# Query, output and memory projections as weight tiles times turned activations, in a hybrid decoder layer on eight cores

## The edit

All of `w_in`'s query chunks, `w_out`, `w_q` and `w_o` (32 chunks) become `DIRECT`. Their products have 128 x 64 weight tiles as stationary operand and 66 activation columns as moving operand, two tiles side by side in the array's columns. The result has features on the partitions, so the turning of queries, of the residual `h`, of `qx` and of `ox` goes away, `h` is kept turned (`h_t`), and the norms are summed by matmuls with ones. The memory's values and the cross probabilities are kept as float32. `w_h2` and `w_l2` (four pairs of rounded slots) go away, and eight chunk buffers `more_h` and two `more_x` come in; chunks are cut four at a time, between the memory's value units. `w_out`'s two displaced chunks go back into plain order, and the openings of buffers are set anew.

```diff
-DIRECT = {kq_chunk("Q", 0, j) for j in range(KT // 2)} | {kq_chunk("Q", 1, j) for j in (2, 3)} | \
-         {WO0, WO0 + 2, WQ0 + 5} | {UP0 + 8 * b + 4 + kk for b in range(NBLK - 1) for kk in range(4)} | \
-         set(range(DN0, NW))
+CUT_CHUNKS = sorted({kq_chunk("K", g, p) for g in range(2) for p in range(NPAIR)} |
+                    {W_IN * g + 8 + i for g in range(2) for i in range(4)} | set(range(MEMK0, MEMV0)) |
+                    {memv_chunk(c) + i for c in range(4) for i in range(2)} |
+                    {UP0 + 8 * b + kk for b in range(NBLK) for kk in range(4)})
+DIRECT = set(range(NW)) - set(CUT_CHUNKS)
...
-    for c in (WO0 + 3, WO0 + 1):
-        order.remove(("w", c))
-        order.insert(order.index(("w", MEMV0 + 1)) + 1, ("w", c))
...
-HL_ALL = 8
-HL_MORE0 = WO0 + 1
-LEAD = 7
-OPENING = {("w", MEMV0): ("T", 4), ("w", WO0): ("K", 4), ("w", WO0 + 12): ("V", 2), ("w", WO0 + 14): ("S", 1), ("w", UP0 + 4): ("G", 2),
-           ("w", UP0 + 8): ("F", 2), ("w", UP0 + 13): ("M", 4), ("w", UP0 + 17): ("L", 1), ("w", UP0 + 18): ("P", 1)}
+OPENING = {("w", MEMV0 + 1): ("X", 2), ("w", WO0 + 1): ("T", 2), ("w", WO0 + 3): ("K", 4), ("w", WQ0 + 2): ("H", 8),
+           ("w", MEMV2 + 2): ("V", 2), ("w", XO0 + 4): ("S", 1), ("w", UP0 + 4): ("G", 2), ("w", UP0 + 8): ("F", 2),
+           ("w", UP0 + 16): ("M", 4)}
...
+                if RING[r] == FIRST_OF["X"]:
+                    sp.wait_ge(used, MEMK0)
                 if RING[r] == FIRST_OF["T"]:
                     sp.wait_ge(used, MEMK0)
                 if RING[r] == FIRST_OF["K"]:
                     sp.wait_ge(s_done, 10)
+                if RING[r] == FIRST_OF["H"]:
+                    sp.wait_ge(y_done, 2 * NPAIR)
...
-            def t_chunk(c, o, a_h, a_l, k0, first, end, a_f=y_f):
+            def two_tiles(o, w, a, start, stop):
+                for n in range(2):
+                    f = slice(n * HD, (n + 1) * HD)
+                    ins = nc.tensor.matmul(o[f, :], w[:, f], a, start=start, stop=stop)
+                return ins
+
+            def feature_rows(c, o, a, k0, first, last_k, w=TOK):
                 chunk_ready(pe, c)
+                wt = entry(RPOS[("w", c)]).rearrange("p (k n) -> p k n", n=512)
                 for j in range(2):
                     k = k0 + j
-                    last = mm3(o, a_h[:, k, :], a_l[:, k, :], wh[:, j, :], wl[:, j, :], k == first, k == end - 1)
+                    for f in range(4):
+                        ins = two_tiles(o[:, f * w:(f + 1) * w], wt[:, j, f * P:(f + 1) * P], a[:, k, 0:w],
+                                        k == first and f == 0, k == last_k and f == 3)
+                ins.then_inc(used, 1)
...
-            unit(("MV", 1, 0))
-            turn_h(0, h1_add, 3, YB, a1_turned)
-            unit(("MV", 1, 1))
-            turn_h(1, h1_add, 4, SC[0], a1_turned)
...
+            unit(("MV", 0, 1))
             for kk in range(4):
                 wq(0, kk)
-            for kk in range(2):
+            pe.wait_ge(sq1, 2)
+            for k in range(KT):
+                last = nc.tensor.matmul(YB[0:TOK, 140:141], sq[:, k, :], ones, start=k == 0, stop=k == KT - 1)
+            last.then_inc(h1_stat, 1)
+            unit(("MV", 1, 0))
+            for kk in range(4):
                 wq(1, kk)
-            wq(1, 2)
-            turn_q(0)
-            wq(1, 3)
-            pe.wait_ge(a1_lo, 2)
             xscores(0)
+            unit(("MV", 1, 1))
+            xscores(1)
...
             def h2_part(half):
-                dve.wait_ge(used, XO0 + (6, 8)[half])
-                t = h[0:TOK, half * 512:(half + 1) * 512]
-                nc.vector.tensor_tensor(t, PJ[half][0:TOK, :], t, ALU.add).then_inc(h2_add, 1)
+                dve.wait_ge(used, USED[XO0 + (5, 7)[half]])
+                t = half_of(h_t, half)
+                nc.vector.tensor_tensor(t, tiles((PT[1], YB)[half], 4, TOK), t, ALU.add).then_inc(h2_add, 1)
```

More of the change, by code:

```diff
@@ L166, in cut_slots @@
 def cut_slots():
-    chunks = [c for c in range(NW) if c not in DIRECT]
     slots, last = {}, {}
[L170 to L173, removed]
+    for i, c in enumerate(CUT_CHUNKS):
+        slots[c] = i % HL
+        last[c] = CUT_CHUNKS[i - HL] if i >= HL else None
     return slots, last
@@ L181 @@
 for _g in range(2):
-    UNITS += [("K", _g, p) for p in range(NPAIR)] + [("V", _g, 0, 0), ("QT", _g)]
+    UNITS += [("K", _g, p) for p in range(NPAIR)] + [("V", _g, 0, 0)]
     UNITS += [("V", _g, 0, i) for i in range(1, NT)] + [("V", _g, 1, i) for i in range(NT)]
@@ L234, in cut_after @@
         n = next_cut(c)
-        if n is not None and n < WO0:
+        if n is not None and n < MEMV1:
             cut_chunk(n)
@@ L285, in group @@
             ew.append(("QS", g))
+        ew.append(("QT", g))
+        if g:
             cut_after(c0 + 5)
@@ L338, in hymba_layer, with in_turn @@
         PJ, SC, PT, YB = bank[0:3], bank[3:5], bank[5:7], bank[7]
+        @contextmanager
+        def in_turn():
+            with ExitStack() as turn_ctx:
+                yield lambda name, shape, dt=F32: turn_ctx.enter_context(nc.sbuf_tensor(name, shape, dt))
         raw = sb("raw", [P, 6, CH])
-        w_h = sb("w_h", [P, HL, CH], F32R)
-        w_l = sb("w_l", [P, HL, CH], F32R)
+        w_h, w_l = sb("w_h", [P, HL, CH], F32R), sb("w_l", [P, HL, CH], F32R)
         vec = sb("vec", [P, 193])
@@ L382, in hymba_layer @@
         minima, sums, inv_s = sb("minima", [P, 16]), sb("sums", [P, 16]), sb("inv_s", [P, 16])
-        S_X, S_MEM, S_Y, S_H1, S_H2, S_FIN = range(6)
-        ss, ms, mh, rm = (sb(n, [P, 6, 8]) for n in ("ss", "ms", "mh", "rm"))
+        S_X, S_MEM, S_H1, S_H2, S_FIN = range(5)
+        ss, ms, mh, rm = (sb(n, [P, 5, 8]) for n in ("ss", "ms", "mh", "rm"))
         NEWTON = 3
[L386 to L397, removed]
+        rs = sb("rs", [P, 5, NEWTON + 1, 8])
+        halves = sb("halves", [P, 3])
+        r_x, r_g, r_dup = sb("r_x", [P, 1]), sb("r_g", [P, 1]), sb("r_dup", [P, 1])
         with in_turn() as sbt:
-            q_tok = sbt("q_tok", [P, GW])
+            q_f = sbt("q_f", [P, NPAIR, TOK])
             q_h, q_l = sbt("q_h", [P, NPAIR, P], F32R), sbt("q_l", [P, NPAIR, P], F32R)
@@ L495, in hymba_layer @@
[L495 to L498, removed]
+        h1_scaled, h1_add, a1_full, sq1, h1_stat = (sem(n) for n in (
+            "h1_scaled", "h1_add", "a1_full", "sq1", "h1_stat"))
+        rx_ready, qx_hi, qx_lo = (sem(n) for n in ("rx_ready", "qx_hi", "qx_lo"))
@@ new lines, in hymba_layer @@
+        xs_done, xmax_ready, nmax_ready, xp_exp, xinv, xp_norm, xp_turned, xp_put = (sem(n) for n in (
+            "xs_done", "xmax_ready", "nmax_ready", "xp_exp", "xinv", "xp_norm", "xp_turned", "xp_put"))
+        xv_done, ox_put = sem("xv_done"), sem("ox_put")
+        h2_add, a2_full, a2_hi, a2_lo, sq2, h2_stat, rg_ready, rdup_ready = (sem(n) for n in (
+            "h2_add", "a2_full", "a2_hi", "a2_lo", "sq2", "h2_stat", "rg_ready", "rdup_ready"))
+        g_scaled, u_scaled, g_turned, u_turned = (sem(n) for n in ("g_scaled", "u_scaled", "g_turned", "u_turned"))
@@ L499, in hymba_layer @@
+        g_kept, g_tap2, g_tap1, g_conv, g_silu = (sem(n) for n in (
+            "g_kept", "g_tap2", "g_tap1", "g_conv", "g_silu"))
         hid_ready = sem("hid_ready")
@@ L538, in entry @@
             views = [raw[:, n, :] for n in range(6)] + [more[:, n, :] for n in (6, 7)] + \
-                    [more_t[:, n, :] for n in range(4)] + \
-                    [more[:, n, :] for n in range(6)] + [flat(k_s)] + [more_f[:, n, :] for n in (0, 2, 1, 3)] + \
-                    [more_m[:, n, :] for n in range(4)] + [flat(lg), flat(pr)]
+                    [more_x[:, n, :] for n in range(2)] + [more_t[:, n, :] for n in range(2)] + \
+                    [more[:, n, :] for n in range(4)] + [more_h[:, n, :] for n in range(8)] + \
+                    [more[:, n, :] for n in (4, 5)] + [flat(k_s)] + [more_f[:, n, :] for n in (0, 2, 1, 3)] + \
+                    [more_m[:, n, :] for n in range(4)]
             return views[s]
@@ L608, in hymba_layer, with inv_rms_wide, over, tiles @@
         RMS_DONE = 3 + 2 * NEWTON
+        def inv_rms_wide(dve, signal, x, n, width, at):
+            m_s, m_h, r_m, r_0, r_1 = (at[:, n * i:n * (i + 1)] for i in range(5))
+            nc.vector.tensor_scalar(m_s, x, 1.0 / width, EPS, ALU.mult, ALU.add).then_inc(signal, 1)
+            nc.vector.tensor_scalar(m_h, x, -0.5 / width, -0.5 * EPS, ALU.mult, ALU.add).then_inc(signal, 1)
+            dve.wait_ge(signal, 2)
+            nc.vector.tensor_scalar(r_0.bitcast(I32), m_s.bitcast(I32), -0.5, float(0x5f3759df), ALU.mult, ALU.add)\
+              .then_inc(signal, 1)
+            dve.wait_ge(signal, 3)
+            for t in range(NEWTON):
+                nc.vector.tensor_tensor(r_m, r_0, r_0, ALU.mult).then_inc(signal, 1)
+                dve.wait_ge(signal, 4 + 3 * t)
+                nc.vector.tensor_tensor(r_m, r_m, m_h, ALU.mult).then_inc(signal, 1)
```

(132 more changed lines are left out.)

555 lines of the change are left out of this document (164 added, 391 removed).

## The computation

```python
# SEQ 512, D_MODEL 1024, MEM_LEN 256, 8 + 8 heads of 64, 4 cross heads of 256, D_FF 2816, all float32
def hybrid_mixer(a, w_in, b_forget, g_fox, g_moba, w_out):
    q_f, k_f, v_f, f_logit, q_m, k_m, v_m = jnp.split(a @ w_in, cuts, axis=-1)
    o_f = fox_attention(q_f, k_f, v_f, log_f)        # causal softmax with a forget gate
    o_m = moba_attention(q_m, k_m, v_m, slopes)      # causal, blocks of 256, ALiBi
    y = jnp.concatenate([rmsnorm(o_f, g_fox), rmsnorm(o_m, g_moba)], axis=-1)
    return y @ w_out
...
def memory_cross_attention(a, mem_n, w_q, w_kv, w_o):
    q = a @ w_q;  k, v = jnp.split(mem_n @ w_kv, 2, axis=-1)
    p = softmax(q k^T * CROSS_HEAD_DIM ** -0.5)      # per head
    return (p v) @ w_o
...
h = h + hybrid_mixer(rmsnorm(h, g_mix), ...)
h = h + memory_cross_attention(rmsnorm(h, g_cross), rmsnorm(mem, g_mem), ...)
h = h + conv_glu_ffn(rmsnorm(h, g_ffn), ...)         # w_up 1024 x 5632, 3 taps, w_down 2816 x 1024
return rmsnorm(h, g_final)
```

## Baseline

| | |
|---|---|
| time, two runs | 322.29 and 350.26 us |
| profiled execution: its own time | 321.75 us |
| profiled execution: span | 319.9 us, the slowest of 8 cores (315.2 to 319.9) |
| mean granted TensorE clock of the cores | 0.982 to 0.995 |
| TensorE matmul busy | 304.1 us (95%) |
| VectorE, ScalarE busy | 197.3 us (62%), 168.5 us (53%) |
| DMA | 76.33 MB, 239 GB/s on average |
| chain of waits | TensorE 77%, DMA 12%, VectorE 5%, ScalarE 2% |

### Its profile

One profiled execution on the slowest core, in us unless ns is written; L12 is line 12 of the kernel. 1 busy time (PEld: TensorE's weight loads), 2 busy tenths in 40 slices (PEclk: granted clock), 3 DMA queues, 4 the chain that ended last, 5 costly groups with the idle time before them and its releaser, 6 DMA issues.

```text
span 319.9 us, 5275 instructions; the slowest of 8 cores (315.2 to 319.9 us)
## 1 busy us (share of the span) xinstructions
PE 304.1 (95%) x1995; PEld 228.6 (71%) x1995; DVE 197.3 (62%) x398; ACT 168.5 (53%) x306; POOL 34.1 (11%) x53
## 2 busy tenths in 40 slices
PE   7997999999999999999999999999889999999971
PEld 5575389998877689999996685997446666656530
DVE  2725778755477747456769678876748768642025
ACT  3756455536553335245358573776649866832012
POOL 3005940010010104203300000000000000000000
PEclk9999799999999999999999999999999999999997
DMA  7999991532633290059997999999999999999931
GB/s 167 338 287 345 321 312 69 136 125 72 193 131 131 73 286 39 0 136 287 320 314 213 274 325 298 292 313 300 301 340 332 330 327 322 336 329 326 337 134 34
DMA packets 21574, 76.33 MB, mean 239 GB/s; under 512 B 2411, under 2 KB 2539, under 8 KB 21549
## 3 DMA queue, kind: packets, MB, share of 16 engines
q1 hardware_dynamic: 21469, 75.73, 74.9%
q0 software_dynamic: 80, 0.26, 0.3%
HBM read 75.72 MB, written 0.26 MB: 238 GB/s over the span
## 4 chain that ended last, share of the span: by engine, by line
PE 77%; DMA 12%; DVE 5%; ACT 2%; SPq 1%; issue 1%; ACTq 0%
PE bank L1525 20%; PE bank L1526 19%; PE bank L1527 19%; DMA more<-stream 6%; PE bank L1825 6%; PE bank L1558 5%; DMA h<-own 4%; PE bank L1569 3%; DVE w_l L561 2%; DMA raw<-stream 2%; PE bank L1631 2%; PE bank L1894 1%; PE bank L1600 1%; PE bank L1599 1%; ACT y_f L913 1%
## 5 line engine op out<-in xcount | busy, mean ns | idle before, releaser
L561 DVE TENSOR_TENSOR w_l<-raw,w_h 128x1024 fp32r<-128x1024 f32 x37 | 45.1, 1231 | 13.9 <-ACT w_h L555 13.9
L555 ACT ACTIVATE w_h<-raw 128x1024 fp32r<-128x1024 f32 x37 | 38.3, 1049 | 6.9 <-PE bank L1527 5.4
L1525 PE MATMUL bank<-w_h,a_l 128*66 128x512 f32 x94 | 38.7, 411 | 1.4 <-DVE a_l L1317 1.2
L1526 PE MATMUL bank<-w_l,a_h 128*66 128x512 f32 x94 | 36.9, 393 | 0.0
L1527 PE MATMUL bank<-w_h,a_h 128*66 128x512 f32 x94 | 36.9, 392 | 0.0
L1525 PE MATMUL bank<-w_h,x_l 128*128 128x256 f32 x128 | 36.7, 287 | 0.0
L1527 PE MATMUL bank<-w_h,x_h 128*128 128x256 f32 x128 | 36.0, 281 | 0.0
L1526 PE MATMUL bank<-w_l,x_h 128*128 128x256 f32 x128 | 35.9, 281 | 0.0
L561 DVE TENSOR_TENSOR w_l<-more,w_h 128x1024 fp32r<-128x1024 f32 x24 | 29.0, 1218 | 3.7 <-ACT w_h L555 3.7
L1525 PE MATMUL bank<-x_h,w_l 128*128 128x512 f32 x64 | 26.1, 408 | 0.7 <-DVE w_l L1109 0.7
L555 ACT ACTIVATE w_h<-more 128x1024 fp32r<-128x1024 f32 x24 | 24.8, 1052 | 1.9 <-PE bank L1527 1.9
(11 more groups left out here) (256 smaller groups left out, 657.3 us busy)
## 6 DMA issues: line engine op xcount, KB each, us to landing
raw<-stream SPq DMA_DIRECT2D x57, 512.0 KB, 10.3
more<-stream SPq DMA_DIRECT2D x47, 512.0 KB, 11.7
more_f<-stream SPq DMA_DIRECT2D x12, 512.0 KB, 13.6
more_m<-stream SPq DMA_DIRECT2D x10, 512.0 KB, 17.5
more_t<-stream SPq DMA_DIRECT2D x4, 512.0 KB, 7.4
k_s<-stream SPq DMA_DIRECT2D x4, 512.0 KB, 12.7
raw<-stream SPq DMA_DIRECT2D x6, 256.0 KB, 5.6
lg<-stream SPq DMA_DIRECT2D x3, 512.0 KB, 18.6
```

Source lines behind the costliest of these rows:

```text
L555: nc.scalar.activation(cut_slot(c)[0], entry(r), ACT.Copy).then_inc(rounded, 1)
L561: nc.vector.tensor_tensor(o_l, entry(r), o_h.bitcast(F32), ALU.subtract).then_inc(split, 1)
L1525: nc.tensor.matmul(o, sl, mh, start=start, stop=False)
L1526: nc.tensor.matmul(o, sh, ml, start=False, stop=False)
```

## On the chip

Run time went up by 2.6%.

| | before | after |
|---|---|---|
| time, median | 322.27 us | 330.65 us |
| ratio of the two, 95% interval | | 1.0257 (1.0211 to 1.0302): slower |
| profiled execution: time, span | 321.75, 319.9 us | 330.65, 328.8 us |
| spans of the 8 cores | 315.2 to 319.9 us | 318.8 to 328.8 us |
| granted TensorE clock of the cores | 0.982 to 0.995 | 0.956 to 0.983 |

The account below looks back on a forecast made before the run. It took TensorE to bound the kernel until the weight stream restarts after its pause at 120 to 136 us, then the stream. 322 us less 4.6 (earlier restart) and 3.4 (dip) gave 314 us, between 306 and 320.5.

Parts of the forecast that it names:

- With the turns of the queries the stream starts again 4.6 us earlier.: Ahead of the stream's pause at 120 to 136 us: eight cheaper chunks and dropped query turns (about 1 us) save 4.6 us.
- TensorE time counts only up to where the stream starts again; later, only stream time counts.: Whole kernel: TensorE savings shorten it only until the weight stream restarts after pausing at 120 to 136 us; then the stream does.
- the 8.0 forecast: The stream's end: earlier by 4.6 us from its earlier restart and 3.4 us from the dip in its rate.
- The dip that should mostly go (3.4 us): Behind the stream's pause: rates of 213 and 274 GB/s beside 310 cost some 3.4 us; eight more buffers should mostly remove it.
- The saving of the products: The 32 chunks on TensorE: 1.24 us each in the new form, from about 48 to 40 us in all.
- The 11 us of the forecast: TensorE time saved behind the stream's pause at 120 to 136 us: 11 us, said to give TensorE only slack.
- its own prices: TensorE time per chunk: 1.4 us for a cut chunk, 1.72 us for a float32 chunk, 1.24 us in the new form.
- The rival: At 140 to 200 us: buffers held longer stall the queue, the stream ends later, about 330 us; chance of slower 0.06.

Follow-up runs that it names:

- the repeat: The changed kernel with an edit to where the last value chunk is cut that left the order of work the same: 329.83 us, ratio 1.0263 to the kernel before.

## Looking back

### Why the prediction was wrong

- **The outcome.** Forecast were 314 us and a gain of 2.5%; measured were 330.65 us, 2.6% slower. The main cause of the loss is the order of steps in the in-order queues of ScalarE and VectorE, at two places: a late value chunk is rounded ahead of the second head group's queries, and three chunks are rounded ahead of scaling the first gates. With both mended the kernel took 318.05 us, 0.9932 of the kernel before (0.9902 to 0.9962), where it had been 1.0257: some 10 us. (That run also had at most five chunks in flight, which left the pauses told of below as they were; without that, one execution took 317.16 us with the kernel before at 319.89.) Late instruction fetches took a second part, about as large, out of what the change was to gain.
- **"With the turns of the queries the stream starts again 4.6 us earlier."** This step failed. The stream started again at 144.3 us where it had at 139.1, 5.2 us later, and the second head group's first values came at 134.8 us, and at 132.9 to 133.6 in three other runs with the same order of work up to there, where they had come at 130.0. The query chunks now hold their buffers until TensorE has used them. A value chunk that came into such a buffer could be issued only at 104.58 us and landed 5.37 us later, and its rounding stood in ScalarE's queue ahead of the last keys and of the queries. ScalarE waited 9.5 us for it, then TensorE 4.1 us for the queries, and its clock fell to the lower of its two levels, 1.2 GHz (granted clock 0.58 over 115 to 120 us). With the rounding moved behind the first value unit, the stretch from the last values of the first group to the first of the second took 26.1 instead of 30.7 to 31.9 us.
- **"TensorE time counts only up to where the stream starts again; later, only stream time counts."** This step failed too, and it failed on the kernel before. It rests on 19.91 us of waiting for a chunk at the end, and these are the time from the issue of one chunk to its landing: TensorE stood for that chunk 0.2 us, and for the last four that it stood for 2.3 us in all (0 to 2.3 us on the eight cores). The stream was full from 150 us on but for the dip, and TensorE was busy too; both ended the kernel nearly together. So a loss on TensorE beyond 2.3 us had to show, and the changed kernel had lost 7.0 us by its second up block (6.2 in the repeat). With both orders mended the other side shows: the stream's last packet landed at 300.8 us where it had at 309.1, 8.3 us earlier and near the 8.0 forecast, though it had started again no earlier than before (139.4 us), but TensorE did not stand once from 260 us on, and the time was only 4.6 us under that of the profiled execution before (317.16 for 321.75 us).
- **The dip that should mostly go (3.4 us).** It did not: the issuing queue stood 19.1 us at a stretch for TensorE, for 10.9 before, and the rate fell to 230 and 153 GB/s in two slices of 8.2 us, where it had fallen to 213 and 274 in two of 8.0. What the stream gained with both orders mended it gained in spite of it: by 150 us it had moved 28.6 MB, for 27.2 before.
- **The saving of the products.** The mechanism was right, and its size was understated: a chunk took 0.97 us, not 1.24. With both orders mended and at most three chunks in flight, which removed most of the pauses, the projections from the last values to the first up block took 71.7 us, against 83.5 before: 11.8 us saved. The 11 us of the forecast stand there without working: at its own prices the 24 chunks behind the pause go from 34.6 to 29.8 us, which is 4.8; at the measured 0.97 they go to 23.3, which is 11.3. That its figure came out near is luck. In the changed kernel the same stretch took 82.5 us.
- **What took it back.** The missing term is instructions. A chunk went from 12 (6 products and 6 weight loads) to 64 (32 records of each), and four chunks in a row use 256 in 3.9 us. Counted in the trace's records of TensorE's queue, its waits included, the first instruction behind a pause was number 3260, 3516, 3772 or 4796, the same on each core that paused there, and multiples of 256 apart. The median pauses are 2.9 us near 190 and 3.7 us near 230 us, and the clock is at its lower level for 3.4 to 6.8 us behind most of them. The instruction queue moved one packet of 16 KB for each 256 of these instructions (23 for 5948). On all eight cores the packets of the two larger pauses started when TensorE had 1 to 9 instructions left ahead of the boundary, took 1.0 to 1.7 us, and TensorE went on 0.9 to 1.6 us after their end; in the kernel before, counted the same way, no packet started with fewer than 150 left. The pause at 190 us went from all cores when the DMA engines idled (share 0.01 for 1.00) with TensorE's instructions unchanged, its packet then starting with 187 to 257 left; and it went when the instructions were halved. In the kernel before, 256 instructions last 10 to 27.5 us (by the packets of the instruction queue). The Trainium skill, Runtime: NRT & Kernel Launch, section "Instruction fetch mechanics", has the instructions fetched in 16 KiB blocks of 256; the trace agrees (packets of 16 KB, 23 for 16, and the spacing of 256). It calls the cost of crossing a block mostly hidden; here it was 2.4 to 5.1 us at two of the crossings, and the measurement decides.
- **Whether a deep backlog delays the fetch.** It does not: with five chunks in flight a chunk landed 8 us after its issue, not 12 to 19, and the pauses stayed at 1.8 to 4.9 us. The Trainium skill, DMA: Bandwidth & Descriptors, section "Queues, rings and completion order", has each engine take turns between its queues packet by packet, by which a backlog in another queue would not hold a fetch; that agrees. What is late is the start of the packet, not its length; why it starts late on full engines, no run here shows.
- **The gates.** Not foreseen at all: ScalarE waited for the norm of the residual, then rounded three chunks, and only then scaled the first gates, for which TensorE stood 2.5 us on every core, with the lower clock behind it on five. With the rounding moved into the wait, the first up block took 9.7 us again, not 13.0.
- **The rival.** It said that buffers held longer would keep the issuing queue standing between 140 and 200 us, that the stream would end later, and that the time would be 330 us. Buffers were held longer, and the queue did stand longer (from 187 to 207 us); but the stream's last packet landed at 309.3 us, for 309.1 before. What was late was TensorE, from 104 us on, through the in-order queues and the fetches. So its time was right by chance.
- **Left open.** By the end of the first head group the changed kernel was 1.7 us behind the kernel before, and 0.8 to 1.0 us behind in three other runs with the same order of work up to there; where that comes from was not tried. What the kernel would take with all three cured and the stream at full rate was not reached: the run that cured most of them had its stream slowed by the cure.

### What to carry to other kernels

A buffer that is freed at use, not at rounding, moves work at a distance: look at which load comes into it, and at what stands behind that load's first reader in its in-order queue. Count instructions beside columns when products are made small, and compare how long a block of them lasts with how busy the DMA engines are at that time. A wait found on an engine costs more than its length when TensorE's clock falls behind it. And slack is read from the idle time of the engine that is to have it: the chain of waits showed 19.91 us for a chunk on which TensorE had stood 0.2 us.

### What the runs showed of the hardware

- Two 128 x 64 stationary tiles side by side, with 66 moving columns in float32, took 0.97 us a chunk, which has eight such pairs (3.89 us for four chunks); one 128 x 128 tile for each pair took 1.79 us a chunk (7.15 us for four). Half the instructions took nearly twice the time.
- With all DMA engines full (share 1.00), TensorE paused for 2.4 to 5.1 us where it had used up 256 instructions in about 4 us; with the engines idle (share 0.01) it passed the same boundary without a pause.
- The packet of the instruction queue for the next 256 instructions started when TensorE had 150 to 298 left in the kernel before (boundaries counted as in the changed kernel), so about one block ahead and no more; at the pauses it started with 1 to 9 left.
- At most three 512 KB transfers in flight gave mostly 250 to 300 GB/s, five gave the 300 to 350 GB/s of an uncapped stream.
- Spread of cores: the core with 13 us at the lower clock (all its stretches) ended at 318.8 us, the others, with 20 to 30 us, at 321.0 to 328.8; in the kernel before it was 5 to 14 us, and the cores ended within 4.7 us of each other.
